# Forgetting attention's scores by pairs of heads on the two halves of TensorE's rows

## The diff under test

Heads are taken in pairs. The queries and keys of head 2p lie on partitions 0 to 63, those of head 2p+1 on 64 to 127, as the transposes leave them, so one copy by ScalarE serves both; the copies of VectorE go. Each head's scores contract 64 rows. The gates' sums, now in a high and a low part, are added by products of two rows of ones, in rounded form. The jobs of a pair share their indices, the tables are new, and w_out's steps for rows 8 to 11 come first for the left half, then for the right.

```diff
-TAIL += [("w_out", r, h) for r in (8, 9, 10, 11, 0, 1, 2, 3, 4, 5) for h in range(2)]
+TAIL += [("w_out", r, h) for h in range(2) for r in range(8, 12)]
+TAIL += [("w_out", r, h) for r in range(6) for h in range(2)]
 TAIL += [("w_out", r, h) for h in range(2) for r in (6, 7)]
...
-HIGH_AT = {0: (2,), 1: (3,), 3: (4,), 4: (5,), 5: (6,), 6: (7,), 8: (8, 9), 9: (10,), 10: (11,), 12: (12, 13), **{n - 1: (n,) for n in range(14, N_TAIL - 1)}}
-HIGH_AT[N_TAIL - 3] += (N_TAIL - 1,)
-LOW_AT = {0: (2,), 1: (3,), 3: (4,), 4: (5,), 7: (6,), 8: (7,), 9: (8,), 10: (9,), 12: (10, 11), **{n + 1: (n,) for n in range(12, 26)},
-          27: (26, 27), 28: (28,), 29: (29, 30), 30: (31,), **{n - 1: (n,) for n in range(32, N_TAIL)}}
+HIGH_AT = {0: (2,), 1: (3,), 3: (4,), 4: (5,), 5: (6,), 6: (7,), 8: (8, 9), 12: (10,), 13: (11, 12), 14: (13, 14, 15), 16: (16, 17),
+           20: (18, 19, 20, 21, 22), 21: (23,), 24: (24,), 25: (25, 26), 26: (27,), 27: (28,), 29: (29,), 30: (30, 31),
+           31: (32,), 32: (33,), 33: (34, 35)}
+LOW_AT = {0: (2,), 1: (3,), 3: (4,), 4: (5,), 7: (6,), 8: (7,), 9: (8,), 10: (9,), 13: (10,), 14: (11, 12, 13), 15: (14,), 17: (15,),
+          18: (16, 17), 19: (18, 19), **{n: (n,) for n in range(20, 26)}, 27: (26,), 28: (27, 28), 30: (29, 30), 31: (31,), 32: (32,),
+          33: (33, 34), 34: (35,)}
...
-PT0_AT = (11, 14, 16, 19, 21, 24, 26, 28)
-PT1_AT = (12, 15, 17, 20, 22, 25, 27, 29)
-SCORES_AT = (7, 9, *PT1_AT[:-2])
-AV_AT = tuple(i + 2 for i in PT1_AT[1::2])
-
-EARLY_AT = {14: 0, 17: 1}
+PT0_AT = (11, 14, 18, 19, 23, 24, 28, 29)
+PT1_AT = (12, 15, 19, 20, 24, 25, 29, 30)
+SCORES_AT = (7, 14, 19, 24)
+AV_AT = (19, 24, 29, 32)
+
+MAX_AT = (7, 9, 15, 16, 20, 21, 25, 26)
+GATE_T_AT = (21, 31)
+
+EARLY_AT = {14: 0, 24: 1}
...
-        keys = at("keys", [FOX_R, FOX_H, S], F32, RK)
+        keys = at("keys", [P, FOX_H // 2, S], F32, RK)
+        sums_r = at("sums_r", [P, FOX_H // 2, S], FR, RK + 16 * KB)
...
-                    sp.dma_start(keys[FOX_D:FOX_R, :, :].rearrange("p h (b t) -> p (h b) t", t=P),
-                                 row_c[0:FOX_H * NB, :]).then_inc(l_row, 16)
+                    for e in range(2):
+                        for part, row in enumerate((row_h, row_l)):
+                            at_p = FOX_D * e + part
+                            sp.dma_start(sums_r[at_p:at_p + 1, :, :].bitcast(F32).rearrange("p q (b t) -> p (q b) t", t=P),
+                                         row[32 * e:32 * e + 32, :].bitcast(F32)).then_inc(l_row, 16)
...
-            def scores(h):
-                if h == 0:
+            def scores(p):
+
+                if p == 0:
                     pe.wait_ge(s_ka, NB)
-                    pe.wait_ge(s_kd, NB)
-                    pe.wait_ge(s_qs, 2)
-                    pe.wait_ge(l_row, 16)
-                elif h == 1:
+                    pe.wait_ge(s_qs, 1)
                     pe.wait_ge(s_mc, 2)
+                    pe.wait_ge(l_row, 64)
+                    pe.wait_ge(s_or, 1)
                 else:
-                    pe.wait_ge(s_ex, h - 1)
-                bank = S_BANKS[h % 2]
-                mm(bank[:, half(0)], qT[0:FOX_R, h, :], keys[:, h, half(0)], start=True, stop=True)
-                mm(bank[:, half(1)], qT[0:FOX_R, h, :], keys[:, h, half(1)], start=True, stop=False)
-                mm(bank[:, OWN0:], ident, mask, start=False, stop=True).then_inc(s_sc, 1)
+                    pe.wait_ge(s_ex, 2 * p)
+                for c in range(2):
+                    for e in range(2):
+                        d = slice(FOX_D * e, FOX_D * (e + 1))
+                        mm(S_BANKS[e][:, half(c)], qT[d, p, :], keys[d, p, half(c)], start=True, stop=False)
+                for c in range(2):
+                    for e in range(2):
+                        two = slice(FOX_D * e, FOX_D * e + 2)
+                        mm(S_BANKS[e][:, half(c)], ones_r[two, :], sums_r[two, p, half(c)], start=False, stop=(c == 0))
+                for e in range(2):
+                    mm(S_BANKS[e][:, OWN0:], ident, mask, start=False, stop=True).then_inc(s_sc, 1)
...
-            for h in range(FOX_H):
-                extra.setdefault(PT0_AT[h], []).append(lambda h=h: probs_transposes(h, 0))
-                extra.setdefault(PT1_AT[h], []).append(lambda h=h: probs_transposes(h, 1))
-                extra.setdefault(SCORES_AT[h], []).append(lambda h=h: scores(h))
-            for p, i in enumerate(AV_AT):
-                extra.setdefault(i, []).append(lambda p=p: fox_pair(p))
+            for p in range(FOX_H // 2):
+                a, b = 2 * p, 2 * p + 1
+                extra.setdefault(PT0_AT[a], []).append(lambda h=a: probs_transposes(h, 0))
+                extra.setdefault(PT1_AT[a], []).append(lambda h=a: probs_transposes(h, 1))
+                if p:
+                    extra.setdefault(AV_AT[p - 1], []).append(lambda p=p: fox_pair(p - 1))
+                extra.setdefault(PT0_AT[b], []).append(lambda h=b: probs_transposes(h, 0))
+                if p + 1 < FOX_H // 2:
+                    extra.setdefault(SCORES_AT[p + 1], []).append(lambda p=p: scores(p + 1))
+                extra.setdefault(PT1_AT[b], []).append(lambda h=b: probs_transposes(h, 1))
+            extra.setdefault(SCORES_AT[0], []).append(lambda: scores(0))
+            extra.setdefault(AV_AT[-1], []).append(lambda: fox_pair(FOX_H // 2 - 1))
...
             def keys_out(b):
                 act.wait_ge(s_kt, b + 1)
                 if b == 0:
                     act.wait_ge(s_rd, RD * RG_T)
-                af(keys[0:FOX_D, 0:FOX_H:2, b * P:(b + 1) * P],
-                   pS[0:FOX_D, b % 2 * HALF:(b % 2 + 1) * HALF].rearrange("p (h t) -> p h t", t=P), ACT.Copy).then_inc(s_ka, 1)
+                af(keys[:, :, b * P:(b + 1) * P],
+                   pS[:, b % 2 * HALF:(b % 2 + 1) * HALF].rearrange("p (q t) -> p q t", t=P), ACT.Copy).then_inc(s_ka, 1)
...
-            def keys_out(b):
-                dve.wait_ge(s_kt, b + 1)
-                v.tensor_copy(keys[0:FOX_D, 1:FOX_H:2, b * P:(b + 1) * P],
-                              pS[FOX_D:, b % 2 * HALF:(b % 2 + 1) * HALF].rearrange("p (h t) -> p h t", t=P)).then_inc(s_kd, 1)
-
...
                 for h in range(FOX_H):
+                    if i == MAX_AT[h]:
+                        maxima(h)
+                for h in range(FOX_H):
                     if i == PT1_AT[h]:
                         probs_out(h)
-                    if i == SCORES_AT[h]:
-                        maxima(h)
```

More of the change, by code:

```diff
@@ L29 @@
 FOX_H, FOX_D = 8, 64
-FOX_R = FOX_D + 1
 ML_H = 4
@@ L102 @@
 MD = 8
-GD_RAW, GD_LOGS, GD_WEIGHTS, GD_ROWS, GD_MAXIMA, N_GD = 5, 9, 23, 24, 28, 34
+GD_RAW, GD_LOGS, GD_WEIGHTS, GD_ROWS, GD_MAXIMA, N_GD = 5, 9, 24, 26, 30, 36
 def bc(ap, n):
@@ L299, in hybrid @@
         pT_l = at("pT_l", [P, KP, P], FR, o + 5 * KB)
-        row_c = at("row_c", [P, P], F32, o + 4 * KB)
+        row_h = at("row_h", [P, P], FR, o + 4 * KB)
+        row_l = at("row_l", [P, P], FR, o + 4 * KB + 512)
+        ones_r = at("ones_r", [P, P], FR, o)
         o += 6 * KB
         rstd_row = at("rstd_row", [P, S], F32, o)
-        qT = at("qT", [P, FOX_H, P], F32, o)
+        qT = at("qT", [P, FOX_H // 2, P], F32, o)
         hT_l = at("hT_l", [P, KD, P], FR, o)
@@ L357, in hybrid @@
         s_eb, s_ed = sem("ml_exponents_bounded"), sem("ml_decays_masked")
-        s_kq, s_kn, s_kd = sem("k_norm_steps"), sem("k_normalised"), sem("keys_saved_dve")
+        s_kq, s_kn = sem("k_norm_steps"), sem("k_normalised")
         s_og, s_vo = sem("own_gates"), sem("ones_set")
@@ L363, in hybrid @@
         s_h, s_hr, s_hl, s_fin = sem("h_ready"), sem("h_rstd_steps"), sem("hT_lo"), sem("final_steps")
-        s_yr, s_qn = sem("y_rg_ready"), sem("q_normalised")
+        s_yr, s_qn, s_or = sem("y_rg_ready"), sem("q_normalised"), sem("ones_rounded")
         block = ctx.enter_context(nc.Block())
@@ L459, in _ @@
                     g.wait_ge(s_sc, FOX_H - 2)
+                if j == O_PLE + KP:
+                    g.wait_ge(s_av, 3)
                 g.tensor_copy(own_h[i][:, :], own_raw[i][:, :]).then_inc(s_oh, 1)
@@ L674, in k_transposes @@
                     pe.wait_ge(s_ka, b - 1)
-                    pe.wait_ge(s_kd, b - 1)
                 for i in range(4):
@@ L827, in _ @@
                 20: [lambda: rg_gates(2, 1)],
-                14: [lambda: own_k_transposes(0, (s_tr, 1))],
-                18: [lambda: own_scores(0, (s_tr, 1))],
+                15: [lambda: own_k_transposes(0, (s_tr, 1))],
+                19: [lambda: own_scores(0, (s_tr, 1))],
                 23: [lambda: own_part(0, (s_oe, 1))],
@@ L841, in _ @@
                 7: [lambda: state(0, OWN - 1)],
-                11: [lambda: inter(0, (s_qs, 2))],
+                11: [lambda: inter(0, (s_qs, 1))],
                 16: [lambda: own_k_transposes(1, (s_md, 2))],
@@ L854, in _ @@
             phase(4, range(NB), extra)
```

(57 more changed lines are left out.)

## The program it belongs to

```python
u = rmsnorm(h, norm_g[l])
z = jnp.einsum('bsd,de->bse', u, w_in[l])
...
qh = rmsnorm(heads(q), q_g).astype(jnp.float32).transpose(0, 2, 1, 3)
kh = rmsnorm(heads(k), k_g).astype(jnp.float32).transpose(0, 2, 1, 3)
vh = heads(v).astype(jnp.float32).transpose(0, 2, 1, 3)
log_f = jax.nn.log_sigmoid(f_logit.astype(jnp.float32) + b_f.astype(jnp.float32))
c = jnp.cumsum(log_f, axis=1).transpose(0, 2, 1)
...
    s = jnp.einsum('bhqd,bhkd->bhqk', qb, kh) * scale + cq[..., :, None] - c[..., None, :]
...
    w = jax.nn.softmax(s, axis=-1)
    return jnp.einsum('bhqk,bhkd->bhqd', w, vh)
...
y = jnp.concatenate([y_rg, y_fox, y_ml], axis=-1)
h = h + jnp.einsum('bse,ed->bsd', y, w_out[l])
```

## Baseline

| | before |
|---|---|
| median of 3 runs | 383.69 us |
| the profiled execution's own time | 385.12 us |
| span of the profile, slowest core | 383.3 us |
| spans of the 8 cores | 377.9 to 383.3 us |
| granted clock of TensorE, all cores | 0.997 to 1.0 |
| TensorE busy | 365.2 us (95%) |
| VectorE busy | 215.3 us (56%) |
| ScalarE busy | 194.5 us (51%) |
| GpSimd busy | 91.5 us (24%) |

### One profiled run, no edit

One profiled execution on the slowest core, in us unless ns is written; L12 is line 12 of the kernel. 1 busy time (PEld: TensorE's weight loads), 2 busy tenths in 40 slices (PEclk: granted clock), 3 DMA queues, 4 the chain that ended last, 5 costly groups with the idle time before them and its releaser, 6 DMA issues. The chain is left out here.

```text
span 383.3 us, 4803 instructions; the slowest of 8 cores (377.9 to 383.3 us)
## 1 busy us (share of the span) xinstructions
PE 365.2 (95%) x1749; PEld 285.8 (75%) x1749; DVE 215.3 (56%) x389; ACT 194.5 (51%) x344; POOL 91.5 (24%) x91
## 2 busy tenths in 40 slices
PE   0999999999999999999999999999999999999995
PEld 0788877768876767777787888888888766767774
DVE  1844480645598963892744112534226879788656
ACT  2756744343956825745831002412317678665575
POOL 0100364822000064530000000266482000170230
PEclk9999999999999999999999999999999999999999
DMA  6999973400220231200410002532351984354951
GB/s 165 316 276 302 302 222 86 137 29 27 55 55 2 55 84 55 85 1 2 153 68 0 0 2 77 200 84 82 84 146 60 265 282 138 87 182 112 241 178 55
DMA packets 24279, 45.51 MB, mean 119 GB/s; under 512 B 2816, under 2 KB 3648, under 8 KB 24256
## 3 DMA queue, kind: packets, MB, share of 16 engines
q1 hardware_dynamic: 23552, 44.53, 39.4%
q10 hardware_dynamic: 704, 0.69, 0.6%
HBM read 44.64 MB, written 0.52 MB: 118 GB/s over the span
## 5 line engine op out<-in xcount | busy, mean ns | idle before, releaser
L460 POOL CAST own_h<-own_raw 128x512 fp32r<-128x512 f32 x40 | 29.4, 734 | 236.2 <-DMA own_raw<-in_w_own 193.0
L474 PE MATMUL pA<-main_h,xh 128*128 128x512 f32 x188 | 78.2, 416 | 0.8 <-DVE main_l L1285 0.5
L476 PE MATMUL pA<-main_h,xl 128*128 128x512 f32 x188 | 73.6, 392 | 0.0
L475 PE MATMUL pA<-main_l,xh 128*128 128x512 f32 x188 | 73.3, 390 | 0.0
L1285 DVE TENSOR_TENSOR main_l<-main_raw,main_h 128x512 fp32r<-128x512 f32 x82 | 59.0, 754 | 7.8 <-ACT main_h L923 7.3
L462 POOL TENSOR_TENSOR own_l<-own_raw,own_h 128x512 fp32r<-128x512 f32 x40 | 55.3, 1382 | 3.2
L923 ACT ACTIVATE main_h<-main_raw 128x512 fp32r<-128x512 f32 x82 | 48.1, 624 | 13.9 <-DMA main_raw<-in_w_all 13.0
L474 PEld LDWEIGHTS pA<-main_h,xh 128*128 128x128 f32 x188 | 35.3, 188 | 8.4 <-DVE main_l L1285 1.8
L476 PEld LDWEIGHTS pA<-main_h,xl 128*128 128x128 f32 x188 | 35.3, 188 | 7.8
L475 PEld LDWEIGHTS pA<-main_l,xh 128*128 128x128 f32 x188 | 35.4, 188 | 6.7 <-issue 0.7
L474 PE MATMUL pA<-xh,main_h 128*128 128x512 f32 x64 | 27.5, 430 | 0.3 <-ACT vals L956 0.3
(11 more groups left out here) (359 smaller groups left out, 710.5 us busy)
## 6 DMA issues: line engine op xcount, KB each, us to landing
main_raw<-in_w_all SPq DMA_DIRECT2D x40, 256.0 KB, 4.4
own_raw<-in_w_own SPq DMA_DIRECT2D x36, 256.0 KB, 2.7
main_raw<-in_w_out SPq DMA_DIRECT2D x24, 256.0 KB, 3.4
xraw<-in_xT SPq DMA_DIRECT2D x16, 256.0 KB, 8.7
xn<-in_x SPq DMA_DIRECT2D x8, 512.0 KB, 8.5
main_raw<-in_w_own SPq DMA_DIRECT2D x12, 256.0 KB, 5.0
late_raw<-in_w_gate SPq DMA_DIRECT2D x10, 256.0 KB, 8.1
main_raw<-in_w_gate SPq DMA_DIRECT2D x6, 256.0 KB, 9.6
```

The costliest lines, as they stand in the source:

```text
L460: g.tensor_copy(own_h[i][:, :], own_raw[i][:, :]).then_inc(s_oh, 1)
L474: mm(bank, st_h, mv_h, start=first, stop=False)
L475: mm(bank, st_h, mv_l, start=False, stop=False)
L476: return mm(bank, st_l, mv_h, start=False, stop=last)
```

## Measured

Change in run time: -0.68%.

The changed kernel takes 380.55 us against 383.48 us before (medians of 8 runs each). The ratio is 0.9932, 95% interval 0.9916 to 0.9949: 2.0 to 3.2 us faster; the ratio leaves out one execution of the kernel before that took 433.15 us, far slower than its other seven (382.4 to 384.9 us). The profiled execution after took 380.81 us, its slowest core spans 379.0 us.

What follows compares the result with a forecast made beforehand. TensorE, busy 95% of the span, was taken to bound the kernel, so time saved there comes off the end. Sum: 383.7 - 4.2 (scores' products) + 0.7 (waits) = 380.2 us, range 377.0 to 384.5.

Steps and rivals of the forecast that it cites:

- a saving of 4.2 us in the scores' products: Fox's scores on TensorE: pairs replace single heads, saving 0.8 to 1.3 us a pair, 3.2 to 5.1 us in all.
- That the two halves of TensorE's rows overlap: A pair's four score products: 1.72 us instead of 3.43 if halves work together; without overlap the kernel takes 388 us.
- The price of a pair: Fox's scores on TensorE: scores 1.72 us, sums 0.45 to 0.9, masks 0.28; 2.45 to 2.9 us instead of 3.72.
- Waits behind the masks: A pair's first transposes wait for maximum and exponential behind the last mask: 0.5 us in half the pairs, 1 us in all.
- That VectorE, freed of the odd heads' key copies, helps little: Odd keys' copies leave VectorE; they cost TensorE nothing before, so this helps little; no size of its own given.

## Review

### Why the prediction was right, and where its sum was off

The forecast was 380.2 us, by a saving of 4.2 us in the scores' products less 0.7 us of waits. The time is 380.55 us. The mechanism was right, but two terms of the sum were mis-sized, and a gain ahead of the scores that was set at next to nothing made up for part of it. Below, "the scores' stretch" is the time from the first product of the scores to the transposes of h, 56.2 us before and 55.1 us after (medians of the cores).

- **That the two halves of TensorE's rows overlap.** This held. The products of the two heads start 0.01 us apart, and a pair's four take 1.92 us where they took 3.44. With the heads' products kept apart by those for the sums and the mask, a pair took 5.81 us instead of 3.04 and the kernel 398.2 us, part of it by a lower clock on some cores (the stretch grew by 10.7 us on cores at full clock, by up to 21.5 us on the others). The rows before had shown such overlap only for halves of the columns.
- **The price of a pair, forecast at 2.45 to 2.9 us.** It is 3.04 us, a saving of 0.68 us a pair and 2.7 us in all, where 3.2 to 5.1 us were forecast. This is the term that was mis-sized most. The sums' products overlap too, so the low end, 2.45 us, was right for the work itself. What was left out is 0.6 us a pair at the changes between products of 128, 64 and 2 rows: 1.92 us for 1.72 us of scores, 0.66 for 0.46 of sums, 0.46 for 0.28 of masks. Another 0.1 us stands in the step from the product ahead of the pair. In the whole stretch TensorE had 2.55 us less to do.
- **Waits behind the masks, allowed at 1 us and taken at 0.7 us in the sum.** They are 1.3 us: TensorE idles 1.43 us in the scores' stretch of core 0, and idled 0.10 us before. Of the 2.55 us that it has less to do there, 1.2 us reach the end. The largest wait, 0.85 us, is for ScalarE's copy of transposed probabilities, which stands in its queue behind two reads of Fox's gate. With these two reads moved behind the copy, TensorE waited 1.22 us at the next job and the stretch got 0.4 us longer: VectorE waits for the reads too, and then came late with its own copy.
- **The rounding tables (which tile ScalarE and VectorE round at which step), of which the sum said nothing.** With the old tables and all else as changed, the kernel took 385.51 us beside 384.77 us of the kernel before, ratio 1.0013, and TensorE idled 4.1 us in the scores' stretch. So the pairs' saving arrives only with tables that fit the jobs' new places. Without the pairs the new tables could have gained next to nothing, as TensorE was idle only 0.10 us there before.
- **That VectorE, freed of the odd heads' key copies, helps little.** At most 0.3 us was put for it, if that is the step from 1 us to 0.7 us of waits in the sum. The stretch ahead of the scores is 1.0 us shorter. With the key copies and the old places of two mLSTM jobs put back it was 1.6 us longer again, and two waits of TensorE for VectorE had each grown by 0.6 us. Only one of them goes with the copies: the transposes of mLSTM's output (ml_n) wait 0.6 us where a key copy stands ahead of ml_n in VectorE's queue, and don't wait when it is gone. The other, for mLSTM's keys (kw), comes 118 us ahead of the first key copy. It goes with something that the sum didn't have at all: the change also moved that job one step later. A third wait for VectorE, ahead of the RG gates (xc), grew from 0.4 to 0.8 us with the change and takes some of this back.

**The main cause** of the measured outcome is the overlap of two heads' products on the two halves of the rows: TensorE has 2.55 us less work in the scores' stretch, of which 1.2 us arrive, and only with the new places of the rounding. Another 1.0 us comes from ahead of the scores, mostly from two waits for VectorE, one gone with the key copies and one shortened by a job's later place. That makes 2.1 to 2.2 us of the 2.9 us between the medians, inside the interval of 2.0 to 3.2 us. What the rest is stays open. The start of the kernel, up to the RG gates, took 76.9 to 82.1 us on the cores of all the profiles here, and one profile's difference of 0.7 us there says nothing on the change.

That the forecast came within 0.4 us is partly luck. Its own terms, as measured, give 2.55 - 1.33 = 1.2 us, not 3.5 us; 1.0 us from ahead of the scores and some 0.7 us that stay unexplained fill most of the gap. The new order of w_out's steps and the jobs' new places were not measured by themselves.

### What to carry to other kernels

Two float32 products that contract 64 rows can share TensorE when they lie on opposite halves of the partitions; here they also wrote different banks of PSUM, and nothing else was tried. Count with it, but add about 0.2 us for each change of the rows' shape (0.7 us for the three of a pair here), and put no product of another shape between the two. When TensorE is relieved by 2 or 3 us in a stretch where ScalarE and VectorE feed it, look at once at which of their queues stands ahead of the next operand: here the places of roundings of 0.6 us each were worth the whole gain. When a run puts two things back at once, look when each wait comes: one that lies 118 us ahead of the first copy isn't caused by the copies. Read the stretches between fixed events core by core; on most cores they repeat within 0.1 to 0.2 us where the whole time moves by 1 to 3 us, though single cores lay up to 1.7 us off.

### What the runs showed of the hardware

- The order of the scores' four products within a pair doesn't matter. Written as first head, first head, second head, second head, the third still starts 0.01 us after the first, and the four take 1.92 us. The Trainium skill (TensorE: Matmul & The Clock Gate, Part 3: Packing small matmuls — row/col tiling) has matmuls in strict order of the program in start and end; the trace differs, and it decides for this kernel.
- Each change between products of 128, 64 and 2 rows took about 0.2 us: 0.7 us for the three of a pair in common, 1.3 us for the six when the two heads' products stood apart, and 0.5 us for two with the sums' products left out (a pair then takes 2.38 us for 2.0 us of work, and 0.1 us in the step into it).
- TensorE's clock fell where only half of the rows worked. With one head's products at a time, core 6 went from a granted clock of 1.00 to 0.50 (2.4 to 1.2 GHz) while the second head's scores ran, and stayed there for some 10 us, though TensorE was busy throughout: those four records then took 3.45 us instead of 1.91, a product of 128 rows and 512 columns 0.43 us instead of 0.23. Cores 0, 4 and 7 ran the same code at 1.00, with 65.8 us for the scores' stretch instead of 76.6. In that run the clock fell ten times, on five cores, each time while the second head's products ran or right behind them. With both halves at work, after the change, the clock was 1.00 in that stretch on all cores. Half the rows is not all that can go ahead of a fall: with the old rounding tables core 5 went to 0.50 in that stretch once, just after TensorE had taken up work on all rows again behind a wait of 2.84 us.
- A product that contracts 2 rows isn't cheaper than one of 128: with one head alone, two of 512 columns take 0.66 us, where two of 128 rows take 0.46 us. Four of them on both halves take the same 0.66 us.
